# Margins of the staging buffers in place of separate zero stores, and measured durations in the planner

**Profiler page.** The page is one execution under the profiler, slowest core; times in us unless marked ns, Lnnn a source line. Parts: engine busy times, 40 slices in busy tenths (PEclk is TensorE's granted clock), DMA queues, the critical chain, the costliest instruction groups (busy, mean ns, idle before and its releaser), DMA issues.

```text
span 1963.2 us, 34504 instructions; the slowest of 8 cores (1939.2 to 1963.2 us)
## 1 busy us (share of the span) xinstructions
PE 1723.7 (88%) x11190; PEld 893.7 (46%) x11308; DVE 1099.1 (56%) x2108; ACT 974.8 (50%) x1767; POOL 621.2 (32%) x611
## 2 busy tenths in 40 slices
PE   0599987878679999999999889988868999999997
PEld 0354443443345554455554444443324555445543
DVE  0434352665578882299852223756637988138841
ACT  0532366676566552355543422788845555125531
POOL 1113131423144433343323212323224443334423
PEclk9888897989689999999999999999989999999999
DMA  9467878847238643254322445441225664335412
GB/s 143 148 132 115 147 133 151 175 113 151 51 84 179 112 76 108 75 108 66 65 52 91 114 100 98 98 110 66 75 86 133 117 112 71 108 110 101 86 50 85
DMA packets 65935, 205.87 MB, mean 105 GB/s; under 512 B 9184, under 2 KB 21088, under 8 KB 64224
## 3 DMA queue, kind: packets, MB, share of 16 engines
q0 software_dynamic: 27648, 106.06, 32.9%
q1 hardware_dynamic: 38112, 97.60, 15.6%
HBM read 271.70 MB, written 37.98 MB: 158 GB/s over the span
## 4 chain that ended last, share of the span: by engine, by line
PE 64%; DVE 10%; ACT 10%; issue 9%; DMA 5%; POOL 1%; another core or an unknown queue 1%; SPq 0%; DVEq 0%; ACTq 0%; POOLq 0%
PE psf L1060 62%; DVE BIG L1386 7%; ACT BIG L1230 5%; DMA ESC<-sink 2%; ACT TMP L1230 2%; ACT HT L1230 1%; PE psf L1082 1%; ACT XN L1230 1%; DMA gates<-GCT 1%; DMA BIG<-wada 1%; DVE BIG L1579 1%; DVE TMP L1378 0%; DVE BIG L1378 0%; POOL STAT L1596 0%
## 5 line engine op out<-in xcount | busy, mean ns | idle before, releaser
L1060 PE MATMUL psf<-HT,BIG 128*128 128x386 bf16 (+5 forms) x4934 | 916.7, 347 | 24.9 <-DVE BIG L1386 6.9
L1060 PE MATMUL psf<-BIG 128*128 128x512 bf16 (+8 forms) x3546 | 634.2, 372 | 81.8 <-ACT BIG L1230 41.1
L1060 PEld LDWEIGHTS psf<-HT,BIG 128*128 128x128 bf16 x4960 | 488.4, 99 | 437.9 <-issue 101.1
L1386 DVE SCALAR_TENSOR_TENSOR BIG<-psf,VEC,BIG 128x384 f32<-128x384 f32 (+4 forms) x968 | 581.0, 626 | 69.8 <-ACT BIG L1230 33.7
L1060 PEld LDWEIGHTS psf<-BIG 128*128 128x128 bf16 (+3 forms) x3608 | 265.8, 101 | 423.7 <-issue 178.9
L1230 ACT ACTIVATE BIG<-psf,VEC 128x384 f32<-128x384 f32 (+2 forms) x484 | 283.6, 587 | 277.4 <-PE psf L1060 273.6
L1230 ACT ACTIVATE TMP<-psf 128x512 f32<-128x512 f32 (+1 forms) x156 | 92.2, 592 | 377.4 <-PE psf L1060 377.2
L1683 POOL TENSOR_TENSOR BIG<-BIG 128x1152 bf16<-128x1152 bf16 (+1 forms) x88 | 197.2, 2242 | 173.0 <-DVE BIG L1386 163.6
L1596 POOL TENSOR_TENSOR STAT<-STAT,NHALF 128x1 f32<-128x1 f32 x138 | 86.8, 630 | 522.0 <-DVE STAT L1383 521.3
L1230 ACT ACTIVATE BIG<-psf 128x512 bf16<-128x512 f32 (+2 forms) x362 | 198.0, 587 | 90.3 <-PE psf L1060 88.4
L1659 POOL TENSOR_TENSOR XT<-XT,TMP 128x512 f32<-128x512 f32 x136 | 173.9, 1298 | 69.4 <-DVE TMP L1386 68.2
(11 more groups left out here) (77 smaller groups left out, 958.3 us busy)
## 6 DMA issues: line engine op xcount, KB each, us to landing
BIG<-wup POOLq DMA_DIRECT2D x88, 512.0 KB, 6.1
xs_scratch<-XT SPq DMA_DIRECT2D x52, 512.0 KB, 2.6
XT<-xs_scratch SPq DMA_DIRECT2D x51, 512.0 KB, 3.7
BIG<-wada POOLq DMA_DIRECT2D x40, 512.0 KB, 7.4
BIG<-win POOLq DMA_DIRECT2D x32, 512.0 KB, 6.5
XT<-x SPq DMA_DIRECT2D x32, 512.0 KB, 5.2
BIG<-wdn POOLq DMA_DIRECT2D x22, 512.0 KB, 6.2
BIG<-u SPq DMA_DIRECT2D x32, 270.0 KB, 7.6
```

The source lines that it names most:

```text
L1060: return pe.matmul(out, lhsT, rhs, start=start, stop=stop, skip_group_check=True)
L1386: return dve.scalar_tensor_tensor(out=out, in0=in0, scalar=s, in1=in1, op0=op0, op1=op1)
```

**Old kernel.**

| | us |
|---|---|
| median of 3 runs | 1945.51 |
| lowest, highest | 1945.25, 2044.77 |
| the profiled execution | 1964.82 |
| its span on core 6, the slowest | 1963.2 |
| the spans of the other cores | 1939.2 to 1961.9 |

**Computes.**

```
def conformer_conv(val, gate, w_dw, b_dw, ln_g, ln_b):
    u = val * jax.nn.sigmoid(gate)
    u = dwconv(u, w_dw) + b_dw
    return jax.nn.silu(layer_norm(u, ln_g, ln_b))
...
    h = rms_norm(x, g_pre_mix[l]) * (1.0 + sc1) + sh1
    y, yc = token_mixer(h, hc, ...)
    x = x + gt1 * rms_norm(y, g_post_mix[l])
    h = rms_norm(x, g_pre_ffn[l]) * (1.0 + sc2) + sh2
    x = x + gt2 * rms_norm(conv_ffn(h, w_up[l], w_ffn_dw[l], w_down[l]), g_post_ffn[l])
```

**Modification.** The 12 DMAs, the tile `ZERO` and its memset go. Each staging buffer is 560 columns wide in place of 512, with 15 zero columns ahead of the values and 31 behind; `uc` writes the values up to column 527 (a whole group from column 15, the context from 271), and `u_out` stores the values with the zeros that belong beside them: the first group with the 15 before it, the fourth with the 31 behind, the context with 16 behind. `pads` writes these margins, eight memsets more in each layer, and `u_out` waits for it; `u_in` waits for no margins.

The durations of some 40 steps in the planner are changed, and some events that were put down by the planner's clock take the time of the step that makes them (`same`). The ranks and the model of the DMAs stay.

```diff
+SW = 560
-def act(n):
-    return 0.07 + n / 1200
-def dve(n):
-    return 0.08 + n / 960
+def act(n, more=0.0):
+    return 0.05 + more + n / 1200
+def dve(n, more=0.0):
+    return 0.068 + more + n / 960
...
-    done = {("ccb",): 6.0, ("ident",): 3.0, ("perm",): 6.0, ("zeros",): 8.0}
+    done = {("ccb",): 6.0, ("ident",): 3.0, ("perm",): 6.0}
...
+    def same(event, other):
+        done[event] = done[other]
...
-        step("sq", ("ACT", 1.1, ("sq", u)), u=u, t=t, src=src, xn_free=xn_free)
+        step("sq", ("ACT", 1.14, ("sq", u)), u=u, t=t, src=src, xn_free=xn_free)
-        step("ms", ("DVE", 0.16, ("ms", u)), u=u, t=t)
+        step("ms", ("DVE", 0.11, ("ms", u)), u=u, t=t)
-        step("xn", ("DVE", 0.75, ("xn", u)), u=u, t=t)
+        step("xn", ("DVE", 0.67, ("xn", u)), u=u, t=t)
...
-            yield "SP", [out]
+            yield "SP", [out, ("zeros", l)]
             step("u_out", ("SP", 0.1, ("u_st%d" % us,) + key, 0.8), l=l, idx=idx, g=it["g"], N=it["N"], us=us)
...
-            done[("pj_done", l, half, bi)] = now["PE"] + LAG["PE"]
-        done[("proj", l, half)] = now["PE"]
+            same(("pj_done", l, half, bi), ("pj", jobs[0] - 1))
+        same(("proj", l, half), ("pj", jobs[0] - 1))
...
-                step("cvb", ("ACT", act(N), ("cvb", l, T, cc)), l=l, T=T, cc=cc, t_free=t_free)
+                step("cvb", ("ACT", act(N, 0.11), ("cvb", l, T, cc)), l=l, T=T, cc=cc, t_free=t_free)
-            step("hb", ("DVE", 1.1, ("hb", l, T, cc)), l=l, T=T, cc=cc, hb=hb[cc], hb_free=hb_free[cc])
+            step("hb", ("DVE", 0.068 + N / 1920, ("hb", l, T, cc)), l=l, T=T, cc=cc, hb=hb[cc], hb_free=hb_free[cc])
-            step("cen", ("DVE", 1.3, ("cen", l, T, cc)), l=l, T=T, cc=cc)
+            step("cen", ("DVE", dve(N), ("cen", l, T, cc)), l=l, T=T, cc=cc)
-            step("nrm", ("DVE", 1.3, ("nrm", l, T, cc)), l=l, T=T, cc=cc)
+            step("nrm", ("DVE", dve(N), ("nrm", l, T, cc)), l=l, T=T, cc=cc)
...
-        step("pads", ("POOL", 0.6, ("zeros", l)), l=l)
+        step("pads", ("POOL", 1.2, ("zeros", l)), l=l)
...
-        ZERO = sb("ZERO", [128, 32], BF16)
...
-            u_, o = carve(o, [512])
+            u_, o = carve(o, [SW])
...
-                tt(US[us][:, 0:N], psf[f][:, 0:N], TW[t1][:, 0:N], ALU.mult).then_inc(*mark("uc", l, idx, g))
+                tt(US[us][:, 527 - N:527], psf[f][:, 0:N], TW[t1][:, 0:N], ALU.mult).then_inc(*mark("uc", l, idx, g))
...
-            pool.memset(ZERO[:], 0.0)
...
             def pads(l):
+                for u_ in US:
+                    pool.memset(u_[:, 0:15], 0.0)
+                    pool.memset(u_[:, 527:558], 0.0)
                 pool.memset(PP[:, :, 0:1], 0.0)
...
             def u_out(l, idx, g, N, us):
-                off = 2094 if g == 4 else 15 + 512 * g
+                a, b = {0: (0, 527), 3: (15, 558), 4: (271, 543)}.get(g, (15, 527))
+                off = 1823 if g == 4 else 512 * g
+                w.wait_ge(*after("zeros", l))
                 w.wait_ge(*after("uc", l, idx, g))
-                sp.dma_start(out=d_u[l][128 * idx:128 * idx + 128, off:off + N], in_=US[us][:, 0:N]).then_inc(*landed("u_st%d" % us, l, idx, g))
+                sp.dma_start(out=d_u[l][128 * idx:128 * idx + 128, off + a:off + b], in_=US[us][:, a:b]).then_inc(*landed("u_st%d" % us, l, idx, g))
             def u_in(l, T, ub, stores, up_free):
...
-                w.wait_ge(*after("margins", 11))
...
             sp.dma_start(out=CCF[:], in_=d_cc).then_inc(*landed("cc"))
-            w.wait_ge(*after("const"))
-            n = 0
-            for u_ in d_u:
-                for cc in range(2):
-                    for a, b in ((0, 15), (2063, 2094), (2350, 2366)):
-                        sp.dma_start(out=u_[128 * cc:128 * cc + 128, a:b], in_=ZERO[:, 0:b - a]).then_inc(*landed("margins", n))
-                        n += 1
```

More of the change, by code:

```diff
@@ L350, in load @@
         step("x_in", ("SP", 0.1, ("x_ld%d" % (u % 3), u), 1.8), u=u, s=u % 3, i=i, x0=x0, x_free=x_free, stored=stored.get(i))
-        done[("have",) + key] = done[("x_ld%d" % (u % 3), u)]
+        same(("have",) + key, ("x_ld%d" % (u % 3), u))
     def loads(items, x0, key):
@@ L385, in ht @@
         yield engine, [("tr", gid, bank_end(gid, k)), ("ab", gid[0], which)]
-        step(name, (engine, 0.15 + act(len(group) * 128), (name, gid, k)), gid=gid, k=k, f=f, o=o, tiles=group, which=which)
+        step(name, (engine, act(len(group) * 128, 0.2) if engine == "ACT" else 0.03 + len(group) * 128 / 1200, (name, gid, k)), gid=gid, k=k, f=f, o=o, tiles=group, which=which)
     def premix(l, groups, banks):
@@ L457, in rope @@
             yield "POOL", [("rotm", n, 1)]
-            step("roped", ("POOL", N / 400, ("roped", l, it["c"], g)), t1=t1, t2=t2, **it)
+            step("roped", ("POOL", N / 417, ("roped", l, it["c"], g)), t1=t1, t2=t2, **it)
         def ctx_copy(it):
@@ L475, in gate @@
             if kind == "conf" and half == 1 and it["bi"] == 1 and it["g"] == 3:
-                done[("gated", l)] = done[("gate", it["n"])]
+                same(("gated", l), ("gate", it["n"]))
         def value(kind, it, t1, gn, idx, out):
@@ L548, in gnorm @@
                 tb, tb_free = tbs[1], tb_frees[1]
-            step("gsq", ("DVE", dve(N), ("gsq", l, T, ch)), l=l, T=T, ch=ch, tb=tb, tb_free=tb_free)
+            step("gsq", ("DVE", 0.068 + N / 1920, ("gsq", l, T, ch)), l=l, T=T, ch=ch, tb=tb, tb_free=tb_free)
             sq.append(tb)
@@ L572, in u_loads @@
     def u_loads(l, nT):
-        yield "SP", [("zeros",)]
         for T in range(nT):
@@ L676, in values @@
         yield "ACT", [("pv", l, T, c, len(packs) - 1), hold("atmp", 0)]
-        step("lden", ("ACT", act(N), ("lden", l, T, c)), l=l, T=T, c=c, nk=len(packs), a_free=take("atmp", 0, "za", l, T, c))
+        step("lden", ("ACT", act(N, 0.093), ("lden", l, T, c)), l=l, T=T, c=c, nk=len(packs), a_free=take("atmp", 0, "za", l, T, c))
         yield "ACT", [("lden", l, T, c)]
-        step("rden", ("ACT", act(N), ("rden", l, T, c)), l=l, T=T, c=c)
+        step("rden", ("ACT", act(N, 0.04), ("rden", l, T, c)), l=l, T=T, c=c)
         yield "DVE", [("rden", l, T, c), z_free(l, T)]
@@ L705, in residual @@
         yield "POOL", [("post", u, hf), ("res", u, 0) if hf else None]
-        step("res", ("POOL", 1.35, ("res", u, hf)), u=u, hf=hf, t1=t1)
+        step("res", ("POOL", 1.23, ("res", u, hf)), u=u, hf=hf, t1=t1)
     def finish(l, u, i, w, yb, final, y, t1, t, gid):
@@ L865, in program @@
             if l + 1 == DEPTH:
-                done[("ada", l)] = now["PE"]
+                same(("ada", l), ("proj", l, 1))
                 spawn(wup_loads(l))
@@ L893, in wup_after @@
         yield "POOL", [("ada_mm", l + 1, 23)]
-        done[("ada", l)] = at[0]
+        same(("ada", l), ("ada_mm", l + 1, 23))
         yield from wup_loads(l)
```

38 lines of the change are left out of this document (19 added, 19 removed).

**Estimate beforehand.** TensorE is busy 88% of the span, so gains come only where it waits. From the median 1945.5 us, 20 for the start and 4.5 for the order give 1921 us; range 1893 to 1950.

**Effect.** Change in run time: -2.6%.

| | before | after |
|---|---|---|
| median of 4 runs each, us | 1946.72 | 1895.92 |
| ratio | | 0.974, 95% interval 0.9718 to 0.9762 |
| median over the 8 cores of the profiled execution's spans, us | 1941.9 | 1882.5 |

The changed kernel is 2.6% faster, about 51 us (46 to 55). In some runs the cores of one die show a lower granted clock than those of the other; such runs are left out of all ratios here, so a median of all runs can lie above what its ratio says.

A forecast was written before the change was run, and what follows sets the result against it.

The forecast's parts named there:

- the rival with the better order: Mixers: new order fits much better, all 22.6 us of DVE waits and 13 us of exps' waits go; 1890 us, 15%.
- The start: First 90 us: without the zero stores the sinks land early and TensorE's steady stretch begins at 69.6, not 89.8; 20 us.
- Turns of one row: DMA queues at the start: SP's and POOL's alternate one packet each whatever the size, 0.76 us per POOL packet.
- there is no gap so long as SP always has a tile queued: Start: three buffers keep the engines busy, as a tile lands in 7.6 us and is normed in some 4; x7 at 60.8.
- Cover: From 90 to 240 us TensorE has only 5.6 us idle, so the 20 us won earlier are handed on.
- given back: Rival: the start's gain is lost in the first mixer to late ada weight blocks and the gates' HBM trip; 1941 us, 8%.
- The other edits of the zeros: Eight memsets a layer, staging product at an odd column, longer store rows: 0 us, bounds 1 and 1.6 us.
- The order: Changed planner durations reorder the engines' lists, mainly DVE steps in the two mixers; gain of 4.5 us, sign open.
- durations nearer to the trace should misplace fewer DVE steps: Reason given for the new planned order gaining 4.5 us, a fifth of the DVE waits.
- the 22.6 us of waits counted: TensorE's longest waits ending with DVE in the two mixers: 7.2 + 5.9 us in layer 0, 6.2 + 3.3 in layer 1.
- a gain can't be more than the 113.8 us idle in both mixers: Upper bound on the new order's gain: TensorE's idle time in the mixers, 62.2 and 51.6 us.
- the prediction's own sign of being wrong: TensorE's idle time in the mixers moving by more than 15 us either way would show the prediction wrong.

The follow-up runs named there:

- stores_moved: Kernel before, order unchanged, with its 12 zero stores issued later (layer 0's before the first store of values, layer 1's behind its vectors); 0.9925, -14.6 us.
- half_the_stores: Kernel before, with layer 1's six zero stores issued behind that layer's vectors and layer 0's six left ahead of the sinks; two runs, 1943.81 and 1945.65 us.
- margins_alone: Kernel before with the change's zero margins but the old planner durations; 0.9921, -15.4 us.
- old_jitter_1: margins_alone with every old planner duration moved by a fixed -7 to +7% by kind of step; against the kernel before 0.9733, -52.2 us.
- old_jitter_2: margins_alone with every old planner duration moved by a second set of -7 to +7% shares; against the kernel before 0.9714, -55.9 us.
- conf_durations: Kernel before with the margins and only five new DVE durations, those of the chain behind the convolution (hb, cen, nrm, aff, gsq); 0.972, -54.6 us.
- the four shaken ones: Planner durations moved by -7 to +7%: changed kernel twice (-36.9, -47.8 us against the kernel before), margins_alone twice (old_jitter_1, old_jitter_2: -52.2, -55.9 us).
- rank_alone: margins_alone with only the planner rank of the chain behind the convolution (conf norm) set from 0.16 to 0; against the kernel before 0.9848, -29.7 us.

**Why the prediction was right or wrong.**

The time, 1895.9, lies in the range but 25 us below the forecast, and the kernel is faster by more than 2%, which had a chance of 0.19. The case nearest in time was the rival with the better order, 1890, at 15%. That its 36 us come near the order's 39 is luck in part: it counted waits inside the mixers alone, and much of what went was elsewhere.

**The start: mechanism right, size a little off.** Turns of one row are read from the packets of 15 to 20 us before, and stores_moved and half_the_stores bear them out. Forecast 20 us; the steady stretch moved by 17.4 (core medians 88.4 and 71.0), and margins_alone is worth 15.4 us of time (12.5 to 18.4). x7 was to land at 60.8 and landed at 61.91, with 9.2 us from there to the steady stretch in place of 8.8. One step missed: "there is no gap so long as SP always has a tile queued". SP's queue moved nothing from 15 to 20 us, since the first context tile had to wait for more than "some 4 us to be normed": 9 us lie between its `sq` and the issue of x1, most of them DVE's wait for PERM and the product behind it, which the working doesn't have. The sum came out because POOL's queue kept the engines busy meanwhile: both queues together take 65.8 + 31.0 = 96.8% of the first 60 us. A store has 9 packets on an engine and not 8 (the page of before counts 38112 in SP's queue, that of after 36384, and 1728 are 12 x 16 x 9), which changes no term. POOL's queue ended at 60.1 (`rope`, issued at 7.02, took 53.1 us) and not near 55. The ada blocks took a median of 25.2 us to land in place of 20.8, 21% more, as expected.

**Cover.** "Handed on to 240 us" held beyond that: from the steady stretch to the second half of layer 0's FFN margins_alone needs 719.5 us and the kernel before 719.9 (core medians). The rival "given back" did not happen.

**The other edits of the zeros** cost nothing that shows. The staging product takes 0.692 us at its odd column, 0.693 before. POOL's and SP's lists of after at the start of layer 1 (compare):

```profile
1051.12 0.13 POOL L1631 MEMSET BIG<- 128x15 bf16 x1
...
1054.72 12.29 SPq L1706 DMA_DIRECT2D u<-BIG  x4
```

The memsets begin 3.6 us ahead of the first store, which shows no wait for them.

**The order: the term that failed, 4.5 us forecast, 39 measured (35 to 43).** Three things were wrong in it. First the reason, "durations nearer to the trace should misplace fewer DVE steps": old_jitter_1 and old_jitter_2 are as far from the trace as before and gain as much. What the runs show is that the order of before was a bad draw: with old or new durations, whole or in part, six orders with the zeros out of the way gain 37 to 56 us (the changed kernel, conf_durations and the four shaken ones), rank_alone 30, and margins_alone, which keeps the order of before but for some neighbours, only 15. Secondly the place: the windows ended at 520 and 1490, inside the two passages. Of the 22.6 us of waits counted, DVE's TMP in layer 1 does lie in a passage (6.0 and 3.3 us from 1424 to 1500 on core 0, 1.8 after), but the 19.4 us for ACT's TMP and DVE's BIG in layer 0's passage, most of which went, were not among them. Thirdly the bound, "a gain can't be more than the 113.8 us idle in both mixers", leaves out the products' own time: 18.0 of the 43.9 us on core 1, and 16.8 of the 39.4 us of old_jitter_2, came as shorter products at a higher granted clock. That bound was also read too high: in the earlier trace rows 24 and 26 products fewer than weight loads are recorded, and their time counted as idle; on core 7 of the same execution, which has all records, 55.1 and 46.7 us are idle in these stretches in place of 62.2 and 51.6. Counted with the passages, the prediction's own sign of being wrong, over 15 us of TensorE's idle time, is there: 25.9 us on core 1.

What makes the order of before bad stays open. A late chain behind the convolution may have a part in layer 0 (rank_alone, 14 us over margins_alone), but old_jitter_1 gains 52 us with it about as late, and in layer 1 it ends ahead of the attention in both kernels; a kernel that exchanges only the steps around the passage was not tried.

**What to carry to other kernels.**

Count the rows, not the bytes, of small DMAs that stand ahead of a load that matters: while another queue is full, each row waited a turn of that queue's packet, and issuing them later was worth as much as doing without them. Where a list scheduler orders the work, shake its durations by a few per cent and time several orders before crediting an edit of them; here such orders lay between 0.971 and 0.981, and the one that stood, with its zeros out of the way, at 0.992. Compare stretches cut at the same work, check the counts of products against those of weight loads first, and let the cut include the passage between two stages.

**What the runs showed of the hardware that was not expected.**

The passage of layer 0 has a granted clock of 0.83 on core 0 with 21.4 us idle of 99, 0.94 with 11.9 of 85 in old_jitter_2, and 1.00 with 5.8 of 66 after. Divided into slices of 5 us, the 0.83 is made of two levels, 0.50 (1.2 GHz) and 1.00 (2.4 GHz). Before, core 0 (columns as in the earlier trace rows):

```profile
485.00:490.00 5.00, 1.44 (x4) 0.43 (x4) 2.35 (x5) 1.32 (x2) 0.00 (x0) 0.50 0.00 0
490.00:495.00 5.00, 5.00 (x14) 1.81 (x13) 0.00 (x0) 0.69 (x2) 0.00 (x0) 0.55 0.01 3
495.00:500.00 5.00, 5.00 (x32) 2.90 (x30) 3.65 (x9) 2.31 (x5) 2.28 (x3) 1.00 0.00 0
```

It fell between 460 and 465 us, when TensorE had been busy for 2.74 and 2.16 us of the two slices from 455, and rose again when the products from 488.91 on had kept it busy without a pause. Sixteen products of 128x512 took 6.35 us there and 3.61 at 515.51, at 1.00. So what idle time goes with here is more than the idle time itself; no run sets the pauses alone.

A step of DVE can stand for one of POOL. Before, core 0, the 4.85 us that TensorE waits for DVE's BIG at 544.38:

```profile
538.58 4.85 POOL L1683 TENSOR_TENSOR BIG<-BIG 128x1152 bf16<-128x1152 bf16 x2 [9.34 <-DVE BIG L1378]
...
539.30 4.40 DVE L1386 SCALAR_TENSOR_TENSOR BIG<-BIG,VEC,TMP 128x256 bf16<-128x256 bf16 x2 [0.78 <-ACT TMP L1230]
```

The two DVE steps take 1.91 and 2.57 us while POOL's two products run; the six others of their shape, under no such product, take 0.48. This isn't what makes the order bad: old_jitter_1 has the same pair, as long, and gains 52 us.

And one queue can fill all 16 engines alone (102.6% from 15 to 20 us), so that a pause of the other, 5 us in which no token moved, cost little: x7 landed 1.1 us behind the forecast.
